# A two-stage network on one core: the experts' weight units in halves of a chunk, the unit table ahead of the branch

## The chip, the cores and the metric

One core of one Trainium2 chip runs the whole program in one launch. The metric is the device time of one execution in microseconds; lower is better. The median of three runs is compared.

## The reference

Two blocks run one after the other on 256 tokens of width 1024, in fp32. The first is two hybrid layers (a recurrent mixer beside dilated attention, then a dense network). The second is a pooling layer with a gated network and a sparse-attention layer with a mixture of experts. The change lies in the last part, the mixture of eight experts with two chosen for each token:

```python
def moe_ffn(x, router, w_gu, w_down):
    logits = (xt @ router).astype(jnp.float32)
    top_v, top_i = lax.top_k(logits, TOP_K)              # TOP_K = 2
    w = jax.nn.softmax(top_v, axis=-1)
    combine = jnp.einsum('tk,tke->te', w, jax.nn.one_hot(top_i, N_EXPERTS))
    for e in range(N_EXPERTS):                           # 8, hidden width 3584
        y = y + combine[:, e:e + 1] * swiglu(xt, w_gu[e], w_down[e])
```

## The kernel before

**Units.** All weights stream from HBM in units of 128 x 2048 fp32, 1 MB each, in a fixed order. An expert has 42 of them: seven chunks of 512 hidden columns, each with two `up`, two `gate` (the halves i = 0 and 1 of the 1024 input rows) and two `down` units. SyncE (SP) issues the transfers one after another (L3604). In the experts' part they go into a ring of six slots, four in `ring` and two in `AR`. The transfer of a unit waits until the unit six before it has given its slot back.

**Two sides.** Once the router has counted the tokens, a flag chooses between two programs (`all_experts`). In this trace the second side runs, `stages_*`: four stages of two experts each. Of the experts in order of their count, stage s takes the s-th largest (w = 0, "great", up to 128 tokens) and the s-th smallest (w = 1, "few"). `FEW` gives the few tokens: 32 and 32 in stage 0, where the great expert's tokens above 128 also run the few way, and 64 for w = 1 in stages 1 to 3. A stage is 84 units.

**The great way.** Each unit is split: ScalarE (ACT) writes an fp32r copy to `HI` (`part_hi`, L2741), VectorE (DVE) the rest to `LO` (`part_lo`, L2748). There are three buffers of each. TensorE (PE) runs three products for each pair of tiles: hi by hi, lo by hi, hi by lo (L548). **The few way** takes the raw fp32 unit from its slot with the tokens as the stationary operand, two or four groups of them side by side (L2802 for up and gate, L2848 for down). A great unit gives its slot back when `LO` is made (`early`, stages 1 to 3) or when PE's few products have read it (stage 0); a few unit when PE has read it.

**A chunk.** Up goes through Silu on ACT into `GREAT` (L3046), DVE multiplies the gate (L3412), PE turns the result (L2814), ACT and DVE split it into `HTH` and `HTL` (L3073, L3419), and the down products follow. The few rows are evicted to `FEWS` (L3056), turned (L2821), and made into `HSF` (L3082, L3426). In the second half of a chunk's walk, PE also gathers the next stage's tokens (`stage_fetch_tensor`, L2920), four times in a stage.

**The order.** Each engine walks v = 0 to 13 in a stage, v = 2c + w: for chunk c first the great expert's up and gate units, then the few expert's. The down units of chunk c - 1 follow the columns of chunk c of the same expert. At a stage's start `put_back_tensor` (L2933, L2942) returns the former stage's result; DVE adds it to `YA` (L3444) and makes the next weights of the lists (L3405).

**Ahead of the branch.** SP reads the numbers of the first four expert units from `order`. From the fifth on it waits for `TABLE`, which `table_vector` (L3278, twelve small operations of DVE, the first at L3287, the last at L3301) works out from the sorted experts and from `PLAN`, a constant that holds the order of `stage_units`. Two units are split before the branch (`AHEAD`). PE starts the stages when all of this is done. The few tokens of stage 0 are fetched behind the first two `up` units (`fetch_few_tensor`, L2911).

**Names in the change.** `next_unit` takes the next unit of the order, `great_rows` and `few_rows` are the down products, `great_cols` and `few_cols` the up and gate ones, `stage_slots` makes the one-hot `ONE` by which tokens are fetched, `residue` (L3016) copies the scaled input to `YA`, `first_root` (L775) makes ACT load the table of Sqrt.

Of the kernel before, what the change touches and what calls it, by code (L numbers as in the profile page):

```python
# [366 lines left out]
def stage_units(s):  # L367


    units = []  # L370
    for v in range(14):
        c, w = divmod(v, 2)
        ups = [(p, i) for i in range(2) for p in ("up", "gate")]
        if (s, v) == (0, 0):
            ups = [(p, i) for p in ("up", "gate") for i in range(2)]
        units += [(w, p, c, i) for p, i in ups]
        if c:
            units += [(w, "down", c - 1, i) for i in range(2)]
    return units + [(w, "down", 6, i) for w in range(2) for i in range(2)]
# [7 lines left out]
def build(nc, d, out, tables):  # L387
    at, cons_cols, units, place = tables
    dense = len(units) - N_EXP * d["experts"].shape[1]
    with ExitStack() as ctx:  # L390
# [2131 lines left out]
        GREAT = A(4096, 512)  # L2522
        FEWS = two(A(4608, 1024))
        HSF = two(A(5632, 512))
        XF = A(6144, 1024).rearrange("p (b k s) -> p b k s", b=2, k=KB)
        YG, YF = A(7168, 1024), two(A(8192, 1024))
        LISTS = A(9216, 768).rearrange("p (a s) -> p a s", a=3)
        ONE = two(A(9984, 384))
        WT = A(10368, 768).rearrange("p (t a s) -> p t a s", t=2, a=3)
        SEQ, TWO = A(3712, 336)[0:1, :], A(4096, 336)[0:1, :]  # L2530
        PLAN = C("mask_a")[0:1, 0:252]
# [278 lines left out]
        def great_turn(e, s, c):  # L2810
            bank = banks.take(e, s, "turn", c)
            e.wait_ge(*v_bank.of(s, "gate", c))
            for j in range(4):
                ins = e.transpose(bank[:, tile(j)], GREAT[:, tile(j)], ident)  # L2814
            ins.then_inc(*filled.up(s, "turn", c))

        def few_turn_tensor(e, s, w, c):
            bank = banks.take(e, s, "turn few", w, c)
            e.wait_ge(*a_bank.of(s, "few", w, c))
            for b in range(FEW[s][w] // 16):  # L2820
                ins = e.transpose(bank[:, tile(b)], FEWS[:, w, tile(b)], ident)  # L2821
# [16 lines left out]
        def few_rows(e, s, w, c, i, u):  # L2838
# [6 lines left out]
            for k in range(2):  # L2845
                j = 2 * i + k
                for g in range(G):
                    ins = e.matmul(bank[g * n:(g + 1) * n, 0:m], lhsT=HSF[:, w, j * n:j * n + n],  # L2848
# [4 lines left out]
        def stage_rows(e, s, w, c):  # L2853
            if c == 0:
                if w == 0:
                    for nh in range(2):
                        banks.hold(e, BA[nh], "acc", s, nh)
                if FEW[s][w]:
                    banks.hold(e, BA[2 + w], "acc few", s, w)
            for i in range(2):  # L2860
                u = next_unit(e, s, w, "down", c, i)
                if w == 0:
                    great_rows(e, s, c, i, u)
                if FEW[s][w]:
                    few_rows(e, s, w, c, i, u)

        def stage_turn(e, s, w, c):
            if w == 0:
                great_turn(e, s, c)
            if FEW[s][w]:  # L2870
                few_turn_tensor(e, s, w, c)

        def stage_cols(e, s, w, c):
            if w:
                for i in range(2):
                    few_cols(e, s, 1, c, i)
            elif (s, c) == (0, 0):
                for i in range(2):
                    great_cols(e, s, "up", c, i)
                fetch_few_tensor(e)  # L2880
                for i in range(2):
                    great_cols(e, s, "gate", c, i)
                for i in range(2):
                    few_cols(e, s, 0, c, i)
# [77 lines left out]
        def stages_tensor(e):  # L2962
            begin_stages(e, (a_bank, a_done, v_bank, v_done))
            for s in range(STAGES):
                for v in range(14):
                    c, w = divmod(v, 2)
                    stage_cols(e, s, w, c)
                    if v == 0 and s:
                        put_back_tensor(e, s - 1)
                    if v == 1:  # L2970
                        lists_tensor(e, s)
                    if v >= 4 and v - 4 < 4 and s + 1 < STAGES:
                        stage_fetch_tensor(e, s + 1, v - 4)
# [701 lines left out]
```

## Time and profile before

| what | value |
|---|---|
| median of 3 runs | 2203.12 us (2197.28 to 2208.26) |
| profiled execution, its own time | 2201.22 us |
| its span | 2199.4 us |
| mean granted clock of TensorE | 0.964 |
| busy: PE, PE weight load, DVE, ACT | 91%, 68%, 55%, 44% of the span |
| read from HBM | 521.48 MB, 238 GB/s over the span |

The span is what the profile shows from the first to the last instruction. A granted clock of 1.0 is 2.4 GHz. Matmuls are pipelined and their ends are modelled, so a busy PE need not be a PE at its peak; the distance from start to start of two groups is the safer measure. In brackets behind a row of the timeline stands the idle time before it and what ended it.

### The profile page before, as it was taken

To read this page: it belongs to the slowest core of one execution; us is meant where nothing else is said; L and a number is where in the kernel's file an instruction comes from. 1 tells how busy PE (TensorE), PEld (TensorE's weight loads), DVE (VectorE), ACT (ScalarE), POOL (GpSimd) and SP (SyncE) were. 2 spreads that over 40 slices of the span, in tenths; PEclk is the share of its full clock that TensorE was granted. 3 is DMA by queue.
4 is the path that set the end of the run, shared out by engine and by line. 5 is a ranking of instruction groups with operands and counts; after the bars stand their busy time and mean duration, and the time that the engine had idled before them with its cause. 6 is when DMAs were issued, how large, how long until landed. Compare 5 with 4: busy or idle time off the path is not lost.

```text
span 2199.4 us, 27824 instructions
## 1 busy us (share of the span) xinstructions
PE 2011.3 (91%) x10836; PEld 1493.8 (68%) x10836; DVE 1199.1 (55%) x1356; ACT 964.2 (44%) x1139; POOL 20.9 (1%) x33
## 2 busy tenths in 40 slices
PE   8889999989999999999887878879999999999996
PEld 7667998776898788877765555546555656556553
DVE  5965555676655654576766434335445545445543
ACT  5454444555544443444552333334434434434433
POOL 0000000000000000000000000000000000000000
PEclk9989999999999999998898999989999999999998
DMA  7414554431655455543003678888999889989995
GB/s 272 144 49 158 182 184 153 160 137 58 230 184 189 134 200 192 179 146 101 21 1 136 249 311 309 318 338 332 381 379 415 358 354 376 412 363 396 412 413 212
DMA packets 74666, 524.42 MB, mean 238 GB/s; under 512 B 8768, under 2 KB 9216, under 8 KB 12192
## 3 DMA queue, kind: packets, MB, share of 16 engines
q1 hardware_dynamic: 71712, 511.64, 59.9%
q0 software_dynamic: 2816, 10.93, 1.5%
q8 instruction: 88, 1.44, 0.3%
q14 instruction: 50, 0.41, 0.1%
HBM read 521.48 MB, written 1.05 MB: 238 GB/s over the span
## 4 chain that ended last, share of the span: by engine, by line
PE 68%; DVE 14%; ACT 8%; DMA 5%; issue 5%; SPq 0%; DVEq 0%; ACTq 0%
PE psum L548 51%; PE psum L2802 7%; DMA ring<-in_experts 5%; DVE LO L2748 4%; ACT HI L2741 3%; PE psum L2848 2%; DVE AR L1710 1%; ACT HI L531 1%; PE psum L924 1%; PE psum L987 1%; ACT AR L953 1%; DVE AR L941 1%; PE psum L748 1%; PE psum L2920 1%; DVE SML L945 1%
## 5 line engine op out<-in xcount | busy, mean ns | idle before, releaser
L548 PE MATMUL psum<-HI,XT 128*128 128x512 f32 (+1 forms) x2080 | 536.0, 401 | 54.3 <-ACT HI L2741 22.9
L548 PEld LDWEIGHTS psum<-HI,XT 128*128 128x128 f32 x2080 | 395.5, 195 | 169.2 <-ACT HI L2741 32.8
L539 DVE TENSOR_TENSOR LO<-ring,HI 128x2048 fp32r<-128x2048 f32 (+1 forms) x157 | 346.8, 2215 | 281.6 <-ACT HI L531 281.6
L2748 DVE TENSOR_TENSOR LO<-ring,HI 128x2048 fp32r<-128x2048 f32 x118 | 269.3, 2289 | 396.5 <-ACT HI L2741 395.3
L531 ACT ACTIVATE HI<-ring 128x2048 fp32r<-128x2048 f32 (+1 forms) x157 | 289.7, 1850 | 229.8 <-PE psum L548 229.5
L2741 ACT ACTIVATE HI<-ring 128x2048 fp32r<-128x2048 f32 x118 | 224.4, 1908 | 371.6 <-DMA ring<-in_experts 371.6
L548 PE MATMUL psum<-LO,XT 128*128 128x512 f32 (+1 forms) x1040 | 283.6, 395 | 2.1 <-DVE LO L2748 1.2
L548 PE MATMUL psum<-HI,HTH 128*128 128x512 f32 x568 | 232.0, 408 | 28.5 <-ACT HI L2741 21.1
L548 PEld LDWEIGHTS psum<-LO,XT 128*128 128x128 f32 x1040 | 197.2, 194 | 51.8 <-DVE LO L2748 13.1
L548 PE MATMUL psum<-HI,HTL 128*128 128x512 f32 x568 | 228.1, 402 | 0.0
L548 PE MATMUL psum<-LO,HTH 128*128 128x512 f32 x568 | 158.7, 402 | 14.2 <-DVE LO L2748 14.2
L548 PEld LDWEIGHTS psum<-HI,HTH 128*128 128x128 f32 x568 | 109.6, 193 | 56.9 <-ACT HI L2741 23.5
L548 PEld LDWEIGHTS psum<-LO,HTH 128*128 128x128 f32 x568 | 108.0, 193 | 45.9 <-DVE LO L2748 24.1
L548 PE MATMUL psum<-XT,HI 128*128 128x256 f32 (+3 forms) x1088 | 136.4, 283 | 2.2 <-ACT AR L1105 1.5
L548 PEld LDWEIGHTS psum<-XT,HI 128*128 128x128 f32 (+3 forms) x1088 | 132.0, 187 | 6.2 <-ACT AR L1105 2.3
L548 PEld LDWEIGHTS psum<-HI,HTL 128*128 128x128 f32 x568 | 110.5, 195 | 22.2
L2802 PE MATMUL psum<-ring,AR 128*32 128x256 f32 (+1 forms) x816 | 106.8, 479 | 4.6 <-DMA ring<-in_experts 4.6
L2748 DVE TENSOR_TENSOR LO<-AR,HI 128x2048 fp32r<-128x2048 f32 x48 | 108.8, 2288 | 2.5 <-ACT HI L2741 2.4
L2802 PE MATMUL psum<-AR 128*32 128x256 f32 (+1 forms) x752 | 100.8, 476 | 0.8 <-DVE AR L3444 0.8
L2741 ACT ACTIVATE HI<-AR 128x2048 fp32r<-128x2048 f32 x48 | 91.2, 1914 | 12.4 <-DMA AR<-in_experts 11.2
L2848 PE MATMUL psum<-ring,AR 128*32 128x256 f32 (+1 forms) x704 | 93.5, 476 | 0.3 <-DMA ring<-in_experts 0.2
L2802 PEld LDWEIGHTS psum<-ring,AR 128*32 128x32 f32 (+1 forms) x816 | 38.2, 123 | 60.8 <-issue 52.4
(316 smaller groups left out, 1833.4 us busy)
## 6 DMA issues: line engine op xcount, KB each, us to landing
ring<-in_experts SPq DMA_DIRECT2D x224, 1024.0 KB, 8.2
ring<-in_dense SPq DMA_DIRECT2D x149, 1024.0 KB, 4.8
AR<-in_experts SPq DMA_DIRECT2D x112, 1024.0 KB, 8.9
bcs<-in_ln_g POOLq DMA_DIRECT2D x4, 512.0 KB, 4.4
bcs<-in_ln_b POOLq DMA_DIRECT2D x4, 512.0 KB, 5.2
bcs<-in_norm_g POOLq DMA_DIRECT2D x3, 512.0 KB, 3.9
cons<-in_cons POOLq DMA_DIRECT2D x1, 1317.0 KB, 8.0
X<-in_x SPq DMA_DIRECT2D x2, 512.0 KB, 4.2
```

The lines of the kernel that those rows point to most:

```text
L531: e.activation(HI[:, h:h + m], slot(u), ACT.Copy).then_inc(*high.up(u))
L539: e.tensor_tensor(LO[:, h:h + m], slot(u), HI[:, h:h + m].bitcast(F32), ALU.subtract).then_inc(*(freed if u in early else low).up(u))
L548: ins = e.matmul(out_ap, lhsT=a, rhs=b, start=start and n == 0, stop=stop and n == len(pairs) - 1)
L748: ins = e.transpose(bank[:, j * P:(j + 1) * P], src(k0 + j), ident)
L924: e.matmul(bank[:, 0:2 * nk], lhsT=a.qT[:, b, tile(qt)], rhs=a.kz(kind, b)[:, :, 0:nk], start=True, stop=True).then_inc(*filled.up(a.name, ...
L941: e.scalar_tensor_tensor(w3, banks.get(a.name, "s", n)[:, 0:2 * nk].rearrange("p (h k) -> p h k", h=2), 0.125, bc3(a.mask[:, qt, 0:nk], 2, ...
L945: e.tensor_reduce(nm, w3, AX.X, ALU.max, negate=True).then_inc(*v_done.up(a.name, "max", n))
L953: e.activation(w3[:, h, :], w3[:, h, :], ACT.Exp, bias=nm[:, h:h + 1], accum_out=l[:, 2 * b + h:2 * b + h + 1]).then_inc(*a_done.up(a.name ...
L2741: e.activation(HI[:, h:h + UNIT], slot(u), ACT.Copy).then_inc(*high.up(*split(u)))
L2748: e.tensor_tensor(LO[:, h:h + UNIT], slot(u), HI[:, h:h + UNIT].bitcast(F32), ALU.subtract).then_inc(*(freed.up(u) if u in early else low. ...
L2802: ins = e.matmul(bank[g * n:(g + 1) * n, 0:m], lhsT=XF[:, s % 2, 4 * i + k, at:at + n], rhs=raw[:, k, col:col + m], start=i == 0 and k == ...
L2848: ins = e.matmul(bank[g * n:(g + 1) * n, 0:m], lhsT=HSF[:, w, j * n:j * n + n], rhs=raw[:, k, g * m:g * m + m], start=(c, i, k) == (0, 0, ...
```

## The change

- `stage_units`: in a chunk the units go by halves i: up and gate of the great expert, up and gate of the few one, then the same for i = 1. Then the down units of chunk c - 2 (before: c - 1), for each half great and few.
- `GREAT`, `FEWS` and `HSF` have two buffers each, chosen by the chunk's parity, and the waits look two chunks back.
- The engines walk c = 0 to 6 instead of v = 0 to 13. The turn of chunk c - 1 and the rows of chunk c - 2 follow the columns of chunk c; two rows are left for a stage's end. Lists are turned at c = 1 (stage 0: c = 0), `residue` stands at c = 1, the next stage's slots at c = 1.
- `table_vector`, the slots of stage 0 and `fetch_few_tensor` with ACT's copy of it stand ahead of the branch; ACT loads the table of Silu there. `PLAN` holds two orders, for stage 0 and for the others.
- `first_root` at the end no longer waits for DVE.

```diff
@@ stage_units
-    for v in range(14):
-        c, w = divmod(v, 2)
-        ups = [(p, i) for i in range(2) for p in ("up", "gate")]
-        if (s, v) == (0, 0):
-            ups = [(p, i) for p in ("up", "gate") for i in range(2)]
-        units += [(w, p, c, i) for p, i in ups]
-        if c:
-            units += [(w, "down", c - 1, i) for i in range(2)]
-    return units + [(w, "down", 6, i) for w in range(2) for i in range(2)]
+    for c in range(9):
+        if (s, c) == (0, 0):
+            units += [(0, p, c, i) for p in ("up", "gate") for i in range(2)]
+            units += [(1, p, c, i) for i in range(2) for p in ("up", "gate")]
+        elif c < 7:
+            units += [(w, p, c, i) for i in range(2) for w in range(2) for p in ("up", "gate")]
+        if c >= 2:
+            units += [(w, "down", c - 2, i) for i in range(2) for w in range(2)]
+    return units
@@ stage_rows (PE)
+            for i in range(2):
+                u = next_unit(e, s, 0, "down", c, i)
+                great_rows(e, s, c, i, u)
+                if FEW[s][0]:
+                    few_rows(e, s, 0, c, i, u)
+                few_rows(e, s, 1, c, i, next_unit(e, s, 1, "down", c, i))
@@ stage_cols (PE)
                 for i in range(2):
                     for part in ("up", "gate"):
                         great_cols(e, s, part, c, i)
                     if FEW[s][0]:
                         few_cols(e, s, 0, c, i)
+                    few_cols(e, s, 1, c, i)
@@ stages_tensor
+                for c in range(7):
+                    stage_cols(e, s, c)
+                    if c == 0 and s:
+                        put_back_tensor(e, s - 1)
+                    if c == (1 if s else 0):
+                        lists_tensor(e, s)
+                    if 2 <= c < 6 and s + 1 < STAGES:
+                        stage_fetch_tensor(e, s + 1, c - 2)
+                    if c >= 1:
+                        stage_turn(e, s, c - 1)
+                    if c >= 2:
+                        stage_rows(e, s, c - 2)
+                stage_turn(e, s, 6)
+                stage_rows(e, s, 5)
+                stage_rows(e, s, 6)
@@ experts_tensor
             fetch_first_tensor(e)
+            fetch_few_tensor(e)
             e.wait_ge(*v_done.of("many"))
@@ stages_scalar
+                for c in range(7):
+                    if c == 0 and s:
+                        few_out_scalar(e, s - 1, 1)
+                    part_hi(e, 2 if c == 0 else 3)
+                    great_up_scalar(e, s, c)
+                    for w in range(2):
+                        if FEW[s][w]:
+                            few_cols_scalar(e, s, w, c)
+                    if c == (1 if s else 0):
+                        lists_scalar(e, s)
+                    if (s, c) == (0, 1):
+                        residue(e, 1)
+                    if 2 <= c < 6 and s + 1 < STAGES:
+                        stage_fetched_scalar(e, s + 1, c - 2)
+                    if c >= 2:
+                        part_hi(e)
+                    if c >= 1:
+                        stage_turn_scalar(e, s, c - 1)
+                    part_hi(e, 2 if c >= 2 else 1)
+                stage_turn_scalar(e, s, 6)
+                part_hi(e, 3)
                 great_out_scalar(e, s)
                 few_out_scalar(e, s, 0)
                 part_hi(e, 2)
@@ stages_vector
-            stage_slots(e, 0)
+                for c in range(7):
+                    part_lo(e, 2 if c == 0 else 3)
+                    great_gate_vector(e, s, c)
+                    if c == 0:
                         if s:
                             put_back_vector(e, s - 1)
                         stage_weights(e, s)
+                    if 2 <= c < 6 and s + 1 < STAGES:
+                        stage_fetched_vector(e, s + 1, c - 2)
+                    if c >= 2:
+                        part_lo(e)
+                    if c >= 1:
+                        stage_turn_vector(e, s, c - 1)
+                    if c == 1 and s + 1 < STAGES:
+                        stage_slots(e, s + 1)
+                    part_lo(e, 2 if c >= 2 else 1)
@@ experts_vector
             route_vector(e)
+            table_vector(e)
+            first_lo(e, 0)
+            first_lo(e, 1)
+            stage_slots(e, 0)
+            first_lo(e, 2)
+            first_lo(e, 3)
+            split_lo(e)
             shares_vector(e)
+            split_lo(e, AHEAD - 1)
@@ experts_scalar
+            e.activation(sm(1, "root"), EPS[:, 0:1], ACT.Silu).then_inc(*a_done.up())
             for kp in range(4):
                 first_hi(e, kp)
-            split_hi(e, AHEAD)
+            split_hi(e)
+            e.wait_ge(*filled.of("fetch", 0, 0))
+            e.wait_ge(*a_order.last)
+            e.activation(XF[:, 0], ...)
+            split_hi(e, AHEAD - 1)
...
-            begin(e, ("end", "sides"), (a_bank, a_done, v_bank, v_done))
+            begin(e, ("end", "sides"), (a_bank, a_done))
             first_root(e)
+            begin(e, ("end", "sides"), (v_bank, v_done))
```

## Rows read from the trace of the kernel before

**Rows 1.** The page, bandwidth in 40 equal slices of the span

```profile
GB/s 272 144 49 158 182 184 153 160 137 58 230 184 189 134 200 192 179 146 101 21 1 136 249 311 309 318 338 332 381 379 415 358 354 376 412 363 396 412 413 212
```

**Rows 2.** Windows of stages 0 to 3 and one stretch; last columns: clock, DMA share, GB/s

```profile
1199.16:1491.55 292.39, 241.16 (x1974) 161.58 (x1975) 108.63 (x89) 100.71 (x101) 0.00 (x0) 0.92 0.77 300
1491.55:1722.53 230.98, 217.07 (x981) 135.12 (x981) 112.81 (x80) 96.86 (x83) 0.00 (x0) 0.99 0.94 384
1722.53:1957.50 234.97, 220.99 (x967) 137.45 (x966) 113.08 (x80) 97.48 (x83) 0.00 (x0) 0.98 0.93 376
1957.50:2180.21 222.71, 211.11 (x932) 128.97 (x930) 108.95 (x71) 91.88 (x73) 0.00 (x0) 0.99 0.92 378
...
1650.00:1700.00 50.00, 47.75 (x210) 30.76 (x210) 28.16 (x18) 22.55 (x17) 0.00 (x0) 1.00 1.01 420
```

**Rows 3.** Waits of SP's DMA queue, 1180 to 2200: total us, times, longest

```profile
SPq L3604 <- PE psum L2802: 269.1, 63, 20.5
```

**Rows 4.** Timeline, a chunk of stage 0 (start us, us, engine, line)

```profile
1305.81 1.07 PE L2848 MATMUL psum<-ring,AR 128*32 128x256 f32 x16
...
1308.42 1.91 PE L2802 MATMUL psum<-AR 128*32 128x256 f32 x32
1310.26 1.57 PE L2920 MATMUL psum<-AR,X 128*128 128x192 f32 x8
...
1312.41 1.94 PE L2848 MATMUL psum<-ring,AR 128*32 128x256 f32 x32
...
1315.23 1.91 ACT L2741 ACTIVATE HI<-ring 128x2048 fp32r<-128x2048 f32 x1 [16.03 <-DMA ring<-in_experts]
1317.04 0.36 ACT L3056 ACTIVATE AR<-psum 128x256 f32<-128x256 f32 x1
1317.17 2.29 DVE L2748 TENSOR_TENSOR LO<-ring,HI 128x2048 fp32r<-128x2048 f32 x1 [15.22 <-ACT HI L2741]
1317.46 2.13 PE L548 MATMUL psum<-HI,XT 128*128 128x512 f32 x8 [3.11 <-ACT AR L3056]
...
1346.78 1.07 PE L2848 MATMUL psum<-ring,AR 128*32 128x256 f32 x16
```

**Rows 5.** Timeline, a chunk of stage 2: few pairs, great units

```profile
1901.52 3.65 PE L2802 MATMUL psum<-ring,AR 128*64 128x512 f32 x16
...
1905.01 3.60 PE L2802 MATMUL psum<-AR 128*64 128x512 f32 x16
...
1919.42 2.03 PE L548 MATMUL psum<-HI,XT 128*128 128x512 f32 x8
...
1922.22 2.03 PE L548 MATMUL psum<-HI,XT 128*128 128x512 f32 x8
```

**Rows 6.** Timeline, the start of the stages

```profile
1194.31 0.29 DVE L3287 SCALAR_TENSOR_TENSOR AR<-cons,AR 1x84 f32<-1x84 f32 x1
...
1199.16 3.75 PE L548 MATMUL psum<-HI,XT 128*128 128x512 f32 x8 [11.32 <-DVE cons L3301]
1199.65 1.44 SPq L3604 DMA_DIRECT2D AR<-in_experts  x2
...
1206.66 3.68 PE L2911 MATMUL psum<-AR,X 128*128 128x64 f32 x32
...
1212.89 3.36 PE L548 MATMUL psum<-HI,XT 128*128 128x512 f32 x8 [2.54 <-ACT HI L2741]
...
1275.09 2.15 ACT L3016 ACTIVATE AR<-X 128x1024 f32<-128x1024 f32 x2
```

**Rows 7.** Timeline, the start of stage 2, behind the put-back

```profile
1740.63 3.65 PE L2802 MATMUL psum<-AR 128*64 128x512 f32 x16
...
1742.97 1.26 DVE L3405 TENSOR_SCALAR AR<-AR 128x128 f32<-128x128 f32 x4
```

**Rows 8.** Timeline, the end of the kernel

```profile
2187.91 1.28 ACT L775 ACT_TABLE_LOAD   x1 [6.93 <-DVE X L3372]
```

**Rows 9.** Timeline, the end of stage 2, behind a wait of PE

```profile
1948.63 0.63 PE L548 MATMUL psum<-HI,HTL 128*128 128x512 f32 x1
```

More of the change, by code:

```diff
@@ L2819, in few_turn_tensor @@
             e.wait_ge(*a_bank.of(s, "few", w, c))
+            few = few_rows_of(s, w, c)
             for b in range(FEW[s][w] // 16):
[L2821 removed]
+                ins = e.transpose(bank[:, tile(b)], few[:, tile(b)], ident)
             ins.then_inc(*filled.up(s, "turn few", w, c))
@@ L3063, in few_halves, with stage_turn_scalar @@
             bank = banks.get(s, "turn few", w, c)[:, 0:nb * P].rearrange("p (b g s) -> p b g s", b=nb, s=n)
[L3064 to L3082 removed]
+            return HSF[w][:, c % 2, 0:4 * n].rearrange("p (g b s) -> p b g s", g=gh, s=n), bank[:, :, 0:gh], bank[:, :, gh:]
+        def stage_turn_scalar(e, s, c):
+            e.wait_ge(*filled.of(s, "turn", c))
+            if c >= 2:
+                signal, *event = great_ready(s, spot[s, 0, "down", c - 2, 1])
+                e.wait_ge(*signal.of(*event))
+            e.wait_ge(*a_order.last)
+            e.activation(HTH[:, c % 2, 0:4, 0:P],
+                         banks.get(s, "turn", c).rearrange("p (j s) -> p j s", j=4),
+                         ACT.Copy).then_inc(*a_done.up(s, "turn", c))
+            for w in range(2):
+                if FEW[s][w]:
+                    h, up, _ = few_halves(s, w, c)
+                    e.wait_ge(*filled.of(s, "turn few", w, c))
+                    if c >= 2:
+                        e.wait_ge(*used.of(spot[s, w, "down", c - 2, 1]))
+                    e.wait_ge(*a_order.last)
+                    e.activation(h, up, ACT.Silu).then_inc(*a_done.up(s, "silu", w, c))
         def lists_scalar(e, s):
@@ L3281, in table_vector @@
             by = TO[0:1, 1, :]
-            great, few, place_in = [PLAN[:, i * 84:i * 84 + 84] for i in range(3)]
             e.wait_ge(s_plan, 16)
             for s in range(STAGES):
+                great, few, place_in = [PLAN[:, i * 84:i * 84 + 84] for i in ((3, 4, 5) if s else (0, 1, 2))]
                 turn = TWO[:, s * 84:s * 84 + 84]
@@ L3343, in expert_vector @@
         def expert_vector(e, x):
-            begin(e, ("end", x - 1), (v_bank, v_done))
+            begin(e, ("end", x - 1), (v_bank, v_done, a_bank, a_done))
             hf, use, kinds = x % 2, f"moe{x}", KINDS[x]
@@ L3493, in experts_vector @@
             route_vector(e)
-            shares_vector(e)
-            for kp in range(4):
-                first_lo(e, kp)
-            split_lo(e, AHEAD)
-            e.wait_ge(*v_done.of("many"))
-            table_vector(e)
+            table_vector(e)
[5 more added lines that the diff above has]
+            split_lo(e)
+            shares_vector(e)
+            split_lo(e, AHEAD - 1)
             for s in (v_bank, v_done):
@@ L3652, in arrange @@
     first = place["moe0", "up", 0, 0]
-    turns = [(w, place["moe0", part, c, i] - first) for w, part, c, i in stage_units(1)]
-    arrays["plan"] = np.array([[42 * (w == 0) for w, _ in turns] + [42 * (w == 1) for w, _ in turns]
-                               + [j for _, j in turns]], np.float32)
+    turns = [[(w, place["moe0", part, c, i] - first) for w, part, c, i in stage_units(s)] for s in range(2)]
+    arrays["plan"] = np.array([sum([[42 * (w == 0) for w, _ in t] + [42 * (w == 1) for w, _ in t]
+                                    + [j for _, j in t] for t in turns], [])], np.float32)
     arrays["gib"] = a["gate_i_b"].reshape(16)
```

196 lines of the change are left out of this document (58 added, 138 removed).

## The prediction

> **What bounds the kernel now.** I read the page's slices first: bandwidth falls to nearly nothing before the mixture of experts and then climbs from some 300 to over 400 GB/s [rows 1]. That part runs from 1199 to 2180 us, 981 of 2199. Then the same time by stage [rows 2]: stage 0 takes 292.4 us, stages 1 to 3 take 231.0, 235.0 and 222.7. All four read the same 84 units of 1 MB. At the 420 GB/s of the best stretch [rows 2] a unit takes 1.0486/0.420 = 2.5 us, so a stage can't be shorter than 210 us. Stage 0 is 82 us above that floor, with DMA at 77% and the clock at 0.92; the others are 13 to 25 us above it, with PE busy most of the time. So the question is what starves stage 0.
>
> The queue's own waits say it: SP waits longest for the few tokens' column products [rows 3]. Few units keep their ring slot until TensorE has read them, and so do the great ones in stage 0. The timeline of a chunk of stage 0 [rows 4] shows the result. Six units of the few block cost PE only 1305.81 to about 1314.3; the next six must come through six slots that were freed late, so ACT stands 16.03 us idle for DMA, and PE 3.11 us before the next great product, whose LO ends only at 1319.46. From 1305.81 to the same product of the next chunk at 1346.78 it is 41 us, against 30 us of DMA. A great block (PE slower than DMA) and a few block (PE faster than DMA) alternate by six units, which is the whole ring.
>
> **PE's own work.** Great unit: 1922.22-1919.42 = 2.80 us. Few pair of 64 tokens: 1905.01-1901.52 = 3.49 [rows 5]. Few pair of 32: 1310.26-1308.42 = 1.84; a few down unit of 32 is 1.07 by its row, with a modelled end, and start to start nearer 0.95; fetch and the turns of great and one few together 1312.41-1310.26 = 2.15, which I split as 1.4 and 0.75; with the second few the turns are about 1.1 [rows 4]. A chunk of stage 0 is then 6x2.80 + 4x1.84 + 4x0.95 + 1.1 = 29.1, with a fetch 30.5. In stages 1 to 3 it is 16.8 + 3x3.49 + 1.2 = 28.5, with a fetch 29.9. PE's floor and DMA's (30) are nearly equal: only the order can bring them near it.
>
> **The change, part by part.**
>
> *Order by halves.* Units now come great, great, few, few (PE 9.1 us of work in stages 1 to 3, 10 us of DMA), then down great, few, great, few. I laid out the frees of the six slots along PE's order. In stage 0 a chunk frees units 0,1 at +7.5 us, 2,3 at +9.5, 4,5 at +17, 6,7 at +19, and the downs between; every load then lands at least 4 us before PE needs it, and DMA idles 1 to 3 us a chunk. The DMA wait goes. In stages 1 to 3 the slack is also positive.
>
> *What is late next.* On ACT the HI copy of the first down unit is queued behind the few eviction (and the fetched copies), which wait for PE's last few column product. From that end: eviction about 0.6 (0.36 for 32 tokens), HI 1.91, then LO 2.29 [rows 4]. PE has only the turns (1.2) to do meanwhile; with a fetch the whole moves by 1.4 on both sides. PE so waits about 2.5-1.2 = 1.4 for HI and, its eight HI products taking 1.9, 0.45 more for LO: 1.9 a chunk for chunks 2 to 6. Behind it, d1 and the next `up` come in time. In chunk 1 the next `up` is queued behind the eviction, lists, and the turn copies: about 3 us, and in stage 0 behind the residue too, 2.15 [rows 6]: 4.6.
>
> *More switches between fp32r and fp32.* Two round trips more a chunk in stages 1 to 3, none in stage 0. No row shows a switch by itself. Bounds are 0 and 0.5 us a trip (a pair of 32 takes 1.84 where 1.73 is its least in this trace, so about 0.1 is lost at one edge); I take 0.25, 0.5 a chunk.
>
> *Stage ends.* The put-back now stands ahead of chunk 1's first great unit, which needs the LO that DVE makes after four additions and the weights; before, a few block of 7 us covered them [rows 7]. The weights end at 1744.2, LO 2.3 later is 1746.5; PE ended the put-back at about 1739.9 and could go on when the first bank is empty, about 0.8 after its present start at 1740.63, and has 1.9 of HI products: 3.2 lost, with 0.8+0.8 of bank waits; the great eviction ahead of the next stage's HI costs 1.8.
>
> *Table, slots and fetch in front.* Before: two `up` units start at 1199.16, the fetch (3.68) and a wait stand between them and the gates at 1212.89; SP's units 4 and 5 wait for the table until 1199.65 [rows 6]. The table's twelve operations begin at 1194.31, and PE starts when the last ends: 4.6 us. After, by estimate: DVE ends its route when SP gets the order (1182); table 4.6, slots 1.8, four first_lo 2.8 and a split 2.3 make the first LO about 1194; the fetch runs on PE from 1190 to 1194, ACT copies it and splits unit 1 by 1196.8, DVE by 1199.1. PE begins at about 1199.4, the same; but the gates follow at 1206.7 (6 us sooner), and units 4, 5 have landed. Units 6 up still wait for the first few products, so DMA stands idle from about 1197 to 1214.
>
> *Table loads.* The Silu set is loaded earlier (hidden), the Sqrt set before the wait for DVE: 1.28 less at the end [rows 8].
>
> **The sum, stage 0 after.** Chunk 0: two ups 7.5 (1206.66-1199.16), gates 5.6, few 7.3, wait for unit 7 about 3.4: 23.8. Wait for chunk 1's first HI 3.4. Chunk 1: columns 18.6, turns 1.1, wait 4.6: 24.3. Chunk 2: 18.6+1.4+1.1+1.9+9.4 = 32.4. Chunks 3 to 5: 97.2. Chunk 6: 31.0. The tail (turn, two rows): 1.1+18.8 = 19.9. Sum 232.0; two falls of the clock, 2 us each as in [rows 9] (0.63 for a product, some 0.2 more from start to start, some ten of them), make 236. Before 292.4: **-56**.
>
> Stages 1 to 3 after: 42x2.80 + 21x3.49 + 7x1.2 + put-back 5.7 + lists 0.5 + four fetches 5.4 = 211; waits 1.8+0.8+4.0+3.0+5x1.9 = 19.1; switches 3.5: 234 each, 228 without fetches (stage 3). Before 231, 235, 222.7: **+7**. Start 0, end -1.3. Total -50: span 2149, and with the 1.8 us that lie around the span (2201.2 against 2199.4) **2151**. The profiled run lies 0.1% under the median 2203.1, so I take 2151 for the median too.
>
> Of the clock, the row shows products at half rate, 1.2 GHz, behind a wait of PE at the end of stage 2 [rows 9]. The Trainium skill, "TensorE: Matmul & The Clock Gate", section "HAM oscillation — how this bites in real kernels", says that waits for DMA between groups of matmuls can bring the slow clock back in every turn of a loop. This trace agrees for stage 0 (0.92) and not for stages 1 to 3 (0.98 to 0.99), where chunks have waits too. By that rule the new HI wait could cost a slow start in each chunk; see the fourth case.
>
> **Rivals.** (1) As summed: 2151, from 2130 to 2172; chance 0.55. (2) *The DMA floor is reached.* If the HI wait is covered (ACT's queue runs earlier than I think, for the evictions start 0.1 after PE's modelled end), 20 chunks save 1.9: 2113. For it: DMA share 1.01 in a stretch now. Against: ACT's order is fixed. Below, the bound is DMA from 1214 on: 330x2.5 = 825, 2039 and 20 of tail, 2060. Chance 0.22. (3) *The wait only moves.* If slots freed one or two units at a time don't keep DMA fed, a stage 0 chunk stays at 37 instead of 32.4, 5x4.6 = 23 more, and the others lose 1 a chunk, 15: 2189. For it: SP's longest wait is for few products [rows 3], and these still hold slots. Chance 0.15. (4) *Slower.* The one mechanism: the HI wait in chunks 2 to 6 (20 of them) makes the clock fall each time, so that both great down units and the next block run at half rate; 24 starts x 0.2 = 4.8 a chunk, 96 in all: 2247. It decides from (2214-2151)/20 = 3.1 us a chunk. Against: stages 1 to 3 have waits of PE in each chunk now and stand at 0.98 to 0.99 [rows 2]. Chance 0.08.
>
> **Numbers.** 2151; range 2108 to 2190, holding (1), most of (2) and (3). A difference under 0.5% (11 us) can't be told from none here. Faster by more: 0.55+0.22+0.10 = 0.87; within: 0.05; slower: 0.08.
>
> **What would show it.** Stage 0 at 230 to 245 us and DMA share over 0.9; ACT's wait for DMA (16 us a chunk) gone; PE waiting for HI from ACT about 1.5 us once a chunk ahead of the down products; stages 1 to 3 nearly unchanged; the gates of chunk 0 starting 6 us sooner. Wrong would be the forecast if stages 1 to 3 move by more than 10 us each, or if stage 0 stays over 255.

## The result: 0.65% faster, about a quarter of the forecast

| | before | after |
|---|---|---|
| median, us | 2203.12 (2197.28 to 2209.61, 5 runs) | 2189.28 (2186.8 to 2194.1, 5 runs) |
| ratio | | 0.9935, interval 0.9912 to 0.9957 |
| profiled run: time, span | 2201.22, 2199.4 | 2186.8, 2184.1 |
| start of stage 0 | 1199.16 | 1202.79 |
| stages 0 to 3 | 292.4, 231.0, 234.7, 223.0 | 247.4, 242.0, 241.2, 232.6 |

The kernel is 13.8 us faster where 52 were forecast. 2189 lies just inside the range (2108 to 2190), on the number of the third case, but not by that case's mechanism: that it lies inside is luck. A stage is read from its first great product to that of the next one; stage 3 ends where the last put-back begins. In the spans: stage 0 gives back 45.0 us and stages 1 to 3 take 27.1 of them (11.0, 6.5, 9.6); the start costs 1.5, the part ahead, where the code is the same, 2.1, and the end gives 1.1.

The windows of the four stages of after, one a row (us; busy time of PE, PEld, DVE, ACT, POOL; clock, DMA share, GB/s), answer to [rows 2]:

```profile
1202.80:1450.20 247.40, 222.25 (x1943) 151.76 (x1943) 110.67 (x84) 101.80 (x99) 0.00 (x0) 0.95 0.86 347
1450.20:1692.20 242.00, 222.60 (x981) 133.35 (x981) 113.83 (x80) 97.91 (x83) 0.00 (x0) 0.99 0.93 367
1692.20:1933.30 241.10, 222.72 (x964) 133.63 (x964) 113.60 (x79) 98.08 (x83) 0.00 (x0) 0.99 0.93 366
1933.30:2165.90 232.60, 216.03 (x932) 127.21 (x932) 111.34 (x71) 93.65 (x73) 0.00 (x0) 0.99 0.90 361
```

PE's busy time in stage 0 falls from 241 to 222 (the clock rises from 0.92 to 0.95), its idle time from 51 to 25. In stage 1 the idle time rises from 14 to 19, and the busy time by 5.5 at an unchanged clock. So there are two losses to explain there: waits, and more time in the products themselves.

A chunk of stages 1 to 3 in the timeline of PE, after (start us, us, engine, line; what ended the idle time before it in brackets):

```profile
1539.96 2.12 PE L548 MATMUL psum<-HI,XT 128*128 128x512 f32 x8
1541.92 1.09 PE L548 MATMUL psum<-LO,XT 128*128 128x512 f32 x4
1542.85 2.03 PE L548 MATMUL psum<-HI,XT 128*128 128x512 f32 x8
1544.72 1.10 PE L548 MATMUL psum<-LO,XT 128*128 128x512 f32 x4
1545.75 3.65 PE L2802 MATMUL psum<-ring,AR 128*64 128x512 f32 x16
```

Great, great, few pair repeat from 1539.96; the few pair ends where the next HI row starts, at 1549.33. That is 9.37 us where the forecast had 2x2.80+3.49 = 9.09. The turn to the other kind of product costs 0.28 a round trip, spread over its edges (the great units take 2.89 and 2.90 in place of 2.80 [rows 5], the few pair 3.58 in place of 3.49).

The start of a stage and the waits of a chunk, after, PE and DVE from the timeline:

```profile
1475.92 3.06 DVE L3446 TENSOR_TENSOR AR<-AR,psum 128x512 f32<-128x512 f32 x4 [9.26 <-PE psum L2945]
...
1479.02 1.25 DVE L3406 TENSOR_SCALAR AR<-AR 128x128 f32<-128x128 f32 x4
...
1482.52 2.08 PE L548 MATMUL psum<-LO,XT 128*128 128x512 f32 x4 [3.72 <-DVE LO L2748]
1484.39 3.62 PE L548 MATMUL psum<-HI,XT 128*128 128x512 f32 x8
...
1506.45 2.10 PE L548 MATMUL psum<-HI,XT 128*128 128x512 f32 x8 [3.01 <-ACT HI L2741]
...
1529.83 0.50 PE L548 MATMUL psum<-HI,HTH 128*128 128x512 f32 x1 [1.71 <-ACT HI L2741]
...
1532.15 1.19 PE L548 MATMUL psum<-LO,HTH 128*128 128x512 f32 x4 [0.22 <-DVE LO L2748]
```

All three waits of the forecast are there: behind the put-back (additions, weights, then LO), 3.72 and eight products at half rate behind it (3.62 where 2.03 is usual; the granted clock from 1482.5 to 1488 is 0.50); ahead of chunk 2, 3.01; ahead of the down products of each chunk, 1.71 and 0.22.

The table of waits of PE after, from 1180 on (total us, times, longest):

```profile
PE psum L548 <- ACT HI L2741: 53.8, 29, 5.0
PE psum L548 <- DVE LO L2748: 16.6, 28, 3.8
PE psum L2802 <- DMA ring<-in_experts: 5.8, 1, 5.8
```

and ACT's own waits for DMA in stage 0, first after (1202 to 1450), then before (1199 to 1491):

```profile
ACT HI L2741 <- DMA ring<-in_experts: 40.9, 17, 6.4
ACT HI L2741 <- DMA AR<-in_experts: 19.9, 9, 3.1
```

```profile
ACT HI L2741 <- DMA ring<-in_experts: 104.7, 8, 16.9
```

ACT no longer stands 16 us for DMA [rows 4]; its longest such wait is 6.4, and all of them in stage 0 make 61 us in place of 106 (with the 1.4 of before for the slots in `AR`).

The queue of SP still waits most for the few tokens' column products, and more than in [rows 3], but less of it reaches the engines now: ACT waits 61 us in place of 106, and PE itself waits for a transfer once, 5.8 us:

```profile
SPq L3603 <- PE psum L2802: 334.0, 57, 26.6
```

The page's bandwidth row, against [rows 1]: it passes 370 in slice 25, where before's did in slice 29.

```profile
GB/s 274 145 49 144 189 176 155 172 135 48 223 194 192 125 209 183 186 154 101 40 1 135 228 342 395 373 409 298 380 372 406 316 354 386 391 356 346 395 403 223
```

The start of stage 0, against [rows 6]:

```profile
1192.71 7.06 PE L2914 MATMUL psum<-AR,X 128*128 128x64 f32 x32 [4.51 <-DVE AR L3388]
1202.79 3.75 PE L548 MATMUL psum<-HI,XT 128*128 128x512 f32 x8 [3.01 <-ACT HI L531]
...
1210.90 2.03 PE L548 MATMUL psum<-HI,XT 128*128 128x512 f32 x8
...
1227.74 3.64 PE L2802 MATMUL psum<-ring,AR 128*32 128x256 f32 x32 [5.76 <-DMA ring<-in_experts]
```

The fetch now stands ahead of the first unit and runs at half rate (7.06 us for 3.68, at a granted clock of 0.50); ScalarE's copy and the first HI wait for it. The gates follow the start by 8.1 us, not 13.7.

### The profile page after: what moved, and what is told of

Its sections match the earlier page's. It is cut to its first block, busy times and chain, and to the rows that moved or that the text cites. A ratio compares the mean times of both kernels' runs of the same rounds, so it can differ in the third digit from the quotient of the medians.

```text
span 2184.1 us, 27826 instructions
## 1 busy us (share of the span) xinstructions
PE 2014.8 (92%) x10836; PEld 1485.2 (68%) x10836; DVE 1204.8 (55%) x1356; ACT 971.2 (44%) x1140; POOL 21.0 (1%) x33
## 4 chain that ended last, share of the span: by engine, by line
PE 76%; DVE 13%; ACT 7%; issue 3%; DMA 1%; DVEq 0%; SPq 0%; ACTq 0%
PE psum L548 54%; PE psum L2802 9%; PE psum L2853 4%; DVE LO L2748 3%; ACT HI L2741 2%; DVE AR L1710 1%; PE psum L924 1%; PE psum L987 1%; PE psum L2923 1%; ACT HI L531 1%; PE psum L2102 1%; DMA ring<-in_experts 1%; PE psum L729 1%; PE psum L748 1%; DVE AR L941 1%
## 5 line engine op out<-in xcount | busy, mean ns | idle before, releaser
L531 ACT ACTIVATE HI<-ring 128x2048 fp32r<-128x2048 f32 (+1 forms) x157 | 289.7, 1849 | 230.1 <-PE psum L548 229.6
L2748 DVE TENSOR_TENSOR LO<-ring,HI 128x2048 fp32r<-128x2048 f32 x112 | 255.4, 2290 | 217.3 <-ACT HI L2741 215.5
L2741 ACT ACTIVATE HI<-ring 128x2048 fp32r<-128x2048 f32 x112 | 213.1, 1909 | 168.1 <-DMA ring<-in_experts 148.6
L548 PE MATMUL psum<-HI,HTL 128*128 128x512 f32 x568 | 222.1, 391 | 0.0
L2748 DVE TENSOR_TENSOR LO<-AR,HI 128x2048 fp32r<-128x2048 f32 x54 | 123.1, 2291 | 50.0 <-ACT HI L2741 50.0
L2741 ACT ACTIVATE HI<-AR 128x2048 fp32r<-128x2048 f32 x54 | 102.9, 1914 | 74.1 <-DMA AR<-in_experts 70.5
L2802 PE MATMUL psum<-ring,AR 128*32 128x256 f32 (+1 forms) x896 | 119.8, 483 | 5.8 <-DMA ring<-in_experts 5.8
L3059 ACT ACTIVATE AR<-psum 128x512 f32<-128x512 f32 (+1 forms) x35 | 17.9, 512 | 174.5 <-PE psum L2802 174.5
L2853 PE MATMUL psum<-ring,AR 128*32 128x256 f32 (+1 forms) x672 | 92.9, 477 | 0.0
L2802 PE MATMUL psum<-AR 128*32 128x256 f32 (+1 forms) x672 | 88.8, 474 | 0.0
```

The source lines that it names most:

```text
L531: e.activation(HI[:, h:h + m], slot(u), ACT.Copy).then_inc(*high.up(u))
L548: ins = e.matmul(out_ap, lhsT=a, rhs=b, start=start and n == 0, stop=stop and n == len(pairs) - 1)
L2741: e.activation(HI[:, h:h + UNIT], slot(u), ACT.Copy).then_inc(*high.up(*split(u)))
L2748: e.tensor_tensor(LO[:, h:h + UNIT], slot(u), HI[:, h:h + UNIT].bitcast(F32), ALU.subtract).then_inc(*(freed.up(u) if u in early else low. ...
L2802: ins = e.matmul(bank[g * n:(g + 1) * n, 0:m], lhsT=XF[:, s % 2, 4 * i + k, at:at + n], rhs=raw[:, k, col:col + m], start=i == 0 and k == ...
L2853: ins = e.matmul(bank[g * n:(g + 1) * n, 0:m], lhsT=HSF[w][:, c % 2, j * n:j * n + n], rhs=raw[:, k, g * m:g * m + m], start=(c, i, k) == ...
```

## The experiments

Every stage length below is read as in the table above, from the first great product of a stage to that of the next.

### Each part alone

`front_only` is before with the table, the slots, the fetch and the table load ahead of the experts' branch:

```diff
             fetch_first_tensor(e)
+            fetch_few_tensor(e)
...
-                fetch_few_tensor(e)
```

> The kernel before with the table, the slots of stage 0, the few tokens' fetch and the early table load of Silu ahead of the branch; the order of the units stays. Theory A (the order made the gain, and its own costs ate most of it): PE starts the stages 1 to 2 us later as in the changed kernel, the gates 4 us sooner, and the total moves by +1 to -5 us, that is 2198 to 2204. Theory B (the front made the gain of 14 us): 2187 to 2192.

Measured: 2197.05 against 2201.59, ratio 0.9975 (0.9947 to 1.0003); stages 287.3, 231.5, 231.8, 221.7. That is 1 us under theory A's range and far from B's. The front alone can't be told from nothing by its time; stage 0 is 5.1 shorter.

`order_only` is after with that part put back. The order alone:

```diff
             fetch_first_tensor(e)
-            fetch_few_tensor(e)
...
+                fetch_few_tensor(e)
```

> The changed kernel with the table, the slots, the fetch and the table load back where they were: the new order of units alone. Theory A: nearly the whole gain, 2187 to 2196. Theory B: no gain, 2200 or more. Stage 0 at 247 to 255 us, stages 1 to 3 at 242, 241 and 233 as in the changed kernel.

Measured: 2194.16, ratio 0.9969 (0.9953 to 0.9985); stages 254.9, 242.2, 241.2, 232.6. The order alone makes stage 0 37.5 shorter and has all of the loss in stages 1 to 3, which are those of after to 0.2 us: theory A. The front makes stage 0 another 7.5 shorter.

### Is it the bytes?

`half_before` and `half_after` move half of each expert unit from the fifth on:

```diff
-                e.dma_start(slot(u), src).then_inc(s_ring[i], 16)
+                dst = slot(u)
+                if u >= dense + 4:
+                    dst, src = dst[:, 0:UNIT // 2], src[:, 0:UNIT // 2]
+                e.dma_start(dst, src).then_inc(s_ring[i], 16)
```

> The kernel before in which each transfer of an expert's unit from the fifth on brings only half of its columns (the other half of the slot keeps old values; everything else runs unchanged). Theory A: stage 0 loses its DMA waits and falls from 292 to 245 or so, stages 1 to 3 from 231, 235 and 223 to about 220 each, the total to 2110 to 2135. Theory C (stage 0 isn't starved by DMA but bound by the chain of ACT, DVE and PE): stage 0 stays over 280.

> The changed kernel with the same halved transfers. Theory A (DMA no longer binds; PE's waits for HI and LO and the changes between the two kinds of products do): stage 0 falls by the first waits for units, 5 to 10 us, stages 1 to 3 by less than 3 each, the total to 2170 to 2180. Theory D (fine alternation still doesn't feed the ring): each stage falls by 10 us or more, the total to 2145 or less.

Measured, one run each: before 2184.04, stages 284.0, 226.0, 225.0, 215.1; after 2180.91, stages 244.9, 242.1, 242.4, 232.7. After doesn't feel DMA in stages 1 to 3 at all, so their 27 us are not DMA's. Before was the surprise (theory A had 245 us for its stage 0): half the bytes take only 8.4 us off it, and ACT still stands as long (the timeline of before with half transfers):

```profile
1327.30 1.91 ACT L2741 ACTIVATE HI<-ring 128x2048 fp32r<-128x2048 f32 x1 [15.62 <-DMA ring<-in_experts]
...
1329.53 2.62 PE L548 MATMUL psum<-HI,XT 128*128 128x512 f32 x8 [2.73 <-ACT AR L3056]
```

So bandwidth did not starve stage 0. `small_before` cuts the transfers to a sixteenth (`UNIT // 16` in the same edit), to part the landing time from the time of issue.

> The kernel before, with every expert weight transfer from the fifth on cut to its first sixteenth (the products then run on data that is wrong). Theory (stage 0 of before is held by the time at which ring slots are given back, for ScalarE stands idle for a transfer that can't be issued before TensorE has done the few tokens' products): with transfers that take almost nothing, stage 0 still lasts over 265 us (284 with half transfers, 292 with whole ones), and ScalarE still waits 10 us or more a chunk for DMA. Rival (it is the time from issue to landing that holds it, 4.9 us with half transfers): stage 0 falls by 35 us against the half transfers, to 250 or less.

Measured: stages 255.3, 225.5, 225.3, 214.1. Neither theory alone: stage 0 falls by another 28.7, which is near the rival's 35, and still keeps waits of 10.40 and 11.43 us of ACT, as the theory said. The timeline of before with a sixteenth, and its DMA issues of stage 0 (KB each, median us from issue to landing):

```profile
1295.85 1.91 PE L2802 MATMUL psum<-ring,AR 128*32 128x256 f32 x32
...
1299.86 1.91 ACT L2741 ACTIVATE HI<-ring 128x2048 fp32r<-128x2048 f32 x1 [10.40 <-DMA ring<-in_experts]
```

```profile
ring<-in_experts SPq DMA_DIRECT2D x46, 64.0 KB, 1.9
```

The landing (median, for the slots in `ring`, from 1240 to 1440) is 7.0 us with whole transfers in stage 0 of before, 5.0 with half ones, 1.9 with these. Of the 37.1 us between 292.4 and 255.3, 8.4 go with the first half of the bytes and 28.7 with the rest of the bytes and of the landing time; the two shrink together, so these runs don't part them. But the new order alone, with whole transfers, brings stage 0 as far (254.9 in `order_only`) as transfers of 1.9 us do with the old one. What stays of ACT's wait fits the time at which TensorE gives a slot back: the few pair that starts at 1295.85 is read by 1297.6, where the next one starts, and 1.9 us of landing behind it make 1299.5.

The Trainium skill, "DMA: Bandwidth & Descriptors", section "Anatomy of one DMA — SWDGE (gpsimd) path", puts a fixed cost of about 2.0 us on a transfer, most of it the wait for the receipt at its end. The row of 1.9 us for 64 KB agrees in size, though these are issued by SP's queue.

### The waits in stages 1 to 3

`hi_ahead` takes away the wait ahead of the down products, in chunks 2 to 6: ACT splits the first down unit ahead of the few tokens' evictions, and DVE makes its LO ahead of the fetched tiles.

```diff
                     great_up_scalar(e, s, c)
+                    if c >= 2:
+                        part_hi(e)
                     for w in range(2):
...
-                    if c >= 2:
-                        part_hi(e)
```

> The changed kernel; in chunks 2 to 6 ACT splits the first down unit (HI) ahead of the few evictions, and DVE its LO ahead of the fetched tokens. Theory A: PE's wait of 1.7 + 0.2 us ahead of the down products goes in 20 chunks, up to 38 us less than the changed kernel's 2189: 2151 to 2160; a chunk goes from 33.05 to about 31.2 with a fetch and from 31.5 to 30 without. Theory D (DMA binds as soon as PE's wait goes, because 12 units take 30 us and slots come free late): a chunk stays at 32.5 or more, 2175 to 2189.

Measured: 2155.91 against 2202.61, ratio 0.9779 (0.9745 to 0.9813); 33 us under after. Stages 244.2, 230.0, 228.9, 224.5. A chunk with a fetch in stages 1 to 3 is 30.60 in place of 33.06: the wait was worth 2.45, not 1.9 (theory A, and 0.6 us a chunk better than it). In stage 0 the same edit gives only 3.2.

`lo_c0` takes away the wait behind the put-back: DVE makes chunk 1's LO ahead of the additions and the weights.

```diff
                     great_gate_vector(e, s, c)
+                    if c == 0 and s:
+                        part_lo(e)
...
-                    part_lo(e, 2 if c >= 2 else 1)
+                    if c or not s:
+                        part_lo(e, 2 if c >= 2 else 1)
```

> The changed kernel; at the start of stages 1 to 3 DVE makes chunk 1's first LO ahead of the put-back's four additions and the weights. Theory A: PE's wait of 3.7 us for LO goes at three stage starts, and with it the slow clock behind it (about 2.6 us more each): 15 to 19 us less, 2170 to 2175. Theory E (the wait only moves: the additions come later and hold the banks): no change, 2186 to 2192.

Measured: 2173.38, ratio 0.9876 (0.9839 to 0.9913); 16 us under after. Stages 246.4, 237.8, 235.8, 228.3: 4.2, 5.4 and 4.3 less in stages 1 to 3. The wait was 3.7; the rest is the clock behind it. The slow clock can move on: in stage 1 chunk 1 gets 5.3 shorter and chunk 2 1.1 longer, for there the products behind the unchanged wait of 3.01 now run slowly (3.52 for 2.10).

`warm` puts nine idle products ahead of the few fetch:

```diff
             fetch_first_tensor(e)
+            idle(e, 9)
             fetch_few_tensor(e)
```

> The changed kernel with nine idle products on PE between the first fetch and the few tokens' fetch. Theory A: the fetch runs at the full clock, 3.7 us instead of 7.1, and the stages start 2 to 3.4 us sooner: 2186. Rival: ACT and DVE bound the start of the stages anyway, no change.

Measured: 2187.62, ratio 0.9933 (0.9911 to 0.9956). It can't be told from after. The fetch did run at the full clock (3.68 us), but the stages began no sooner by it: they start 19.5 us behind the first product of L2626, which stands ahead of the fetch, where after has 18.8. So something else sets the start, as the rival said; that it is ScalarE and VectorE is not shown, for the profile names no releaser of PE's 3.85 us there.

### The turns between the kinds of products

`down_group` runs the down products of a chunk as great, great, few, few:

```diff
+            us = [[next_unit(e, s, w, "down", c, i) for w in range(2)] for i in range(2)]
             for i in range(2):
-                u = next_unit(e, s, 0, "down", c, i)
-                great_rows(e, s, c, i, u)
-                if FEW[s][0]:
-                    few_rows(e, s, 0, c, i, u)
-                few_rows(e, s, 1, c, i, next_unit(e, s, 1, "down", c, i))
+                great_rows(e, s, c, i, us[i][0])
+            for w in range(2):
+                for i in range(2):
+                    if FEW[s][w]:
+                        few_rows(e, s, w, c, i, us[i][w])
```

> The changed kernel; PE runs the down products of a chunk as great, great, few, few instead of great, few, great, few, with the units' order unchanged. Theory A (each return from fp32 to fp32r products costs about 0.28 us): one trip less in 28 chunks, 8 us less: 2181. Theory F (the changes cost nothing; the chunk's length is all waits): no change, 2187 to 2191; slower if the few slots held longer starve DMA.

Measured: 2207.59, ratio 1.003 (1.001 to 1.005), so 18 us over after. Stages 260.4, 241.7, 244.3, 236.5. A trip less a chunk, and slower: in stage 0 the few slots come back later, and ACT stands for the transfer behind it (its timeline):

```profile
1306.28 1.91 ACT L2741 ACTIVATE HI<-ring 128x2048 fp32r<-128x2048 f32 x1 [9.09 <-DMA ring<-in_experts]
...
1308.25 2.13 PE L548 MATMUL psum<-HI,XT 128*128 128x512 f32 x8 [1.90 <-ACT HI L2741]
```

`half_group` is the same with half transfers, to take DMA out of it.

> The kernel after with half transfers (products on data that is wrong in half of each unit) and with the down products of a half chunk run great, great, few, few in place of great, few, great, few. With DMA out of the way the grouped order shows only what the change between the two kinds of products costs: if each round trip costs 0.28 us, a chunk of stages 1 to 3 loses one trip, 7 x 0.28 = 2 us a stage: 240 us against 242.1, 242.4, 232.7 with half transfers and the alternating order. If a trip costs nothing, they stay within 0.5 us. If grouping makes the slots late even with half transfers, stage 0 (244.9) grows by 5 or more, as it did by 13 with whole transfers.

Measured: stages 247.0, 241.8, 240.4, 233.3, against 244.9, 242.1, 242.4, 232.7. The 2 us a stage don't show: a chunk with a fetch takes 33.30 in place of 33.07. (Stage 2's 2.0 lies mostly in its chunk 2, where the ungrouped run had a slow clock.) Stage 0 grows by 2.1 and not by 13, so with whole transfers it was the late slots. The timeline of PE with half transfers and grouped downs says where they went:

```profile
1532.44 0.50 PE L548 MATMUL psum<-HI,HTH 128*128 128x512 f32 x1 [1.71 <-ACT HI L2741]
...
1534.77 1.21 PE L548 MATMUL psum<-LO,HTH 128*128 128x512 f32 x4 [0.22 <-DVE LO L2748]
...
1538.10 1.20 PE L548 MATMUL psum<-LO,HTH 128*128 128x512 f32 x4 [0.27 <-DVE LO L2748]
1539.22 3.65 PE L2853 MATMUL psum<-ring,AR 128*64 128x512 f32 x16
1542.81 2.14 PE L548 MATMUL psum<-HI,XT 128*128 128x512 f32 x8
```

The few products take 3.59 for both where each alone takes 1.87 (1564.69 to 1566.56 with half transfers, ungrouped), so 0.15 is saved there; but the second great unit now follows the first at once and waits 0.27 for its LO. The down part takes 10.37 in place of 10.13. So in a chunk what one trip less saved went into the wait for VectorE. Where nothing waits, at the end of a stage, the price shows: two great and two few down units at the end of stage 1 take 9.70 us in turn (first two rows, `half_after`) and 9.29 grouped (last two, `half_group`), 0.41 for one trip.

```profile
1669.82 0.50 PE L548 MATMUL psum<-HI,HTH 128*128 128x512 f32 x1
...
1679.52 0.50 PE L548 MATMUL psum<-HI,HTH 128*128 128x512 f32 x1
```

```profile
1685.12 0.50 PE L548 MATMUL psum<-HI,HTH 128*128 128x512 f32 x1
...
1694.41 2.13 PE L548 MATMUL psum<-HI,XT 128*128 128x512 f32 x8
```

### All of it

`all` has the early splits in every chunk, in chunks 0 and 1 too, and the idle products; `half_all` is `all` with half transfers.

```diff
                     great_up_scalar(e, s, c)
+                    part_hi(e)
...
                     great_gate_vector(e, s, c)
+                    part_lo(e)
```

> The three remedies together and in every chunk: ScalarE splits the first down unit ahead of the few tokens' evictions, VectorE splits it ahead of the fetched copies, the put-back's additions and the weights, and nine idle products warm TensorE ahead of the first few fetch. Theory (the waits for the split are what stages 1 to 3 gained too little by, and they add up): 33 us as with the early splits in chunks 2 to 6, 16 as with the early split at the start of a stage, 3 a stage for chunk 1, some 2 for the warm start, 60 in all, against 2189: 2130, with stages 1 to 3 at 222 to 226 us. Rival (the remedies overlap, for each lets the same DMA or PE floor show): no further than 2150, with stages 1 to 3 at 229 or more and ScalarE waiting for DMA where it now splits early.

> The three remedies together, with half transfers (products on data that is wrong in half of each unit). If PE's own work and the splits bound the remedied kernel, its stages are as long as with whole transfers, within 2 us. If DMA bounds it there, they are shorter here by 3 us or more each: stages 1 to 3 at 220 us or under.

Measured: `all` 2130.87 against 2201.27, ratio 0.9689 (0.9666 to 0.9712), 58 us under after: the remedies add up. Stages 247.4, 221.8, 221.0, 217.0. `half_all`, one run: 2111.78, stages 230.1, 221.8, 221.0, 214.3. (The profiled run of `all` is 11 us over its median; its stage 0 starts at 1214.77, so that lies ahead of the stages.) Windows of three chunks of stage 0 and three of stage 1 of `all`:

```profile
1306.20:1340.00 33.80, 31.40 (x285) 21.28 (x281) 16.12 (x12) 14.58 (x14) 0.00 (x0) 1.00 0.97 380
1340.00:1374.70 34.70, 32.20 (x285) 21.12 (x281) 15.75 (x12) 14.56 (x14) 0.00 (x0) 1.00 0.91 365
1374.70:1407.60 32.90, 31.64 (x281) 21.19 (x281) 16.34 (x12) 14.58 (x14) 0.00 (x0) 1.00 0.96 385
1541.40:1572.00 30.60, 30.60 (x138) 18.71 (x136) 15.39 (x11) 14.23 (x12) 0.00 (x0) 1.00 1.00 410
1572.00:1602.60 30.60, 30.60 (x138) 18.71 (x136) 15.76 (x10) 13.89 (x12) 0.00 (x0) 1.00 1.00 409
1602.60:1633.20 30.60, 30.60 (x138) 18.71 (x136) 16.17 (x11) 14.58 (x13) 0.00 (x0) 1.00 1.00 412
```

In stages 1 and 2 PE is busy all of a chunk, and half transfers change nothing: 30.6 us is PE's floor for a chunk with a fetch. DMA is at its own there too or close to it: without a fetch, in stage 3, `all` takes 29.8 a chunk at 420 to 422 GB/s, and `half_all` 29.24. In stage 0 half transfers take 17.3 us off: there the transfers bind, at 365 to 385 GB/s and a DMA share of 0.91 to 0.97 (half transfers also land sooner, so bytes and landing time are not parted); with them its chunks are 30.57. That is the likely reason why `hi_ahead` gave only 3.2 us in stage 0, that the transfers were next behind PE's wait; it was not run with half transfers.

## Why the forecast was wrong

The forecast's span was 2149, the measured one 2184.1: 35 us. Stages 1 to 3 make 19.8 of it, stage 0 11.4, the start and the part ahead 3.6, the end 0.2.

**The step that failed: stages 1 to 3, "+7", measured +27.1.** The sum (234 us a stage, 228 in the last) was too small in two of its terms: the switches between the kinds of products (3.5 a stage) and what a wait costs (1.9 a chunk, 3.2 behind the put-back). `all` parts them. Without the waits it removes, the forecast's sum for the three stages is 696 less 3x(3.2+3.0+5x1.9) = 648.9; `all` takes 659.8, 10.9 more. Of these, 3.0 are waits (PE stands idle for 13.2 us in `all`, where the sum kept 10.2) and 7.9 PE's own work. And after takes 715.8, 56.0 more than `all`, where the waits were put at 47.1: 9 too small. The idle time itself was forecast well: after's gaps of PE in these stages sum to 19.9, 18.4 and 17.6 us, 55.9 in all, for 57.3. What the sum had too small is the time of the products, around the turns and around the waits.

- *Own work.* The sum was added up from products at their least spacing (2.80, 3.49). A turn between fp32r and fp32 was put at 0.25 and measured at 0.28, but only the two extra trips of a chunk were counted. The spacings [rows 5] came from inside blocks, so the two trips that before had already were in no term: four trips cost 1.1 a chunk, not 0.5, which is 13 over the 21 chunks. (The turns L2814 and L2826 were put at 1.2 a chunk and take about 0.8, which gives back some 8; the remaining 3 weren't traced further.) The sum then stood against before's *measured* stages, which hold their trips, so a gain was set against them that wasn't there. Before's own timeline, not shown until now, has the check in it. A chunk of stage 1 without a fetch:

```profile
1618.53 2.14 PE L548 MATMUL psum<-HI,XT 128*128 128x512 f32 x8
...
1648.11 2.13 PE L548 MATMUL psum<-HI,XT 128*128 128x512 f32 x8
```

  It takes 29.58; the forecast's terms make it 28.5. Of the 1.1 between them 0.75 is a wait for LO, and 0.36 is what the two trips take beyond what the turns were put too dear.
- *Waits.* Over the three stages the early HI gives back 32.4 where 28.5 was put down: the wait costs 2.45 a chunk (1.71, 0.22, and some 0.5 until the products flow again), not 1.9, less where DMA is next (stage 3). The early LO gives 13.9 for 9.6: the wait is 3.7, not 3.2, with half-rate products behind it. The rest, chunk 1, is 9.7 for 9.0.

**Stage 0, "-56", measured -45.0.** From chunk to chunk after takes 32.6, 26.4, 35.1, then three times 33.08, then 54.1, against 27.2, 24.3, 32.4, 32.4 and 50.9: 15.4 more, less the 4 put down for the clock. A third of it is in chunk 0, where PE waits 5.8 for DMA, not 3.4. The clock was low at four places, which cost 7.6 by the starts, where the forecast had 5.9: two falls of 2 us, and 1.9 in the 7.5 of the first two units. They are a great unit of 5.25, 4.43 and 4.88 where 2.90 is usual, and a few pair of 3.58 for 1.84.

**The reading of stage 0 was half right.** That slots freed late make ACT wait was right; "41 us against 30 us of DMA" suggested a bandwidth floor near by, and the smaller transfers show that before's stage 0 was held by the order of release and the landing time behind it. The order by halves removed just that: ACT's longest wait for DMA went from 16.9 to 6.4 us.

**The rivals.** (2), the DMA floor: not in after; the transfers bind `all` in stage 0, but at about 33.8 us a chunk, more than the 30 that 420 GB/s would give. (3) gives the measured 2189 by another way: its chunk was to stay at 37, and it is 33.08; what it expected of stages 1 to 3 (5 each) was nearer than the forecast, but their loss isn't for slots, as `half_after` shows. (4), a clock that falls in each chunk: no. The window of a chunk of after stands at 1.00 with the 1.71 us wait in it:

```profile
1573.00:1606.10 33.10, 31.16 (x139) 18.67 (x137) 15.89 (x11) 13.99 (x12) 0.00 (x0) 1.00 0.96 373
```

The 3.01 once a stage is followed by products of full speed (2.10) in stages 1 and 3, and by slow ones in stage 2 (the granted clock from 1746.6 to 1752.1 is 0.69); behind the 3.72 they ran at 1.2 GHz (0.50):

```profile
1746.60 3.02 PE L548 MATMUL psum<-HI,XT 128*128 128x512 f32 x8 [3.01 <-ACT HI L2741]
```

The Trainium skill, "TensorE: Matmul & The Clock Gate", section "HAM oscillation — how this bites in real kernels", tells of waits for DMA that bring the slow clock back in each turn of a loop. Here it came back at four places of stage 0, behind the put-backs and at that one place of stage 2, and not in the chunk loop, whose waits are of 1.71 us.

**What held.** The gates of chunk 0 follow the start 5.6 us sooner (6 was forecast), though the start itself lies 3.6 later; the end gave 1.1 of 1.3; ACT's 16 us waits are gone; the three new waits stand where they were put. Of the signs that the forecast named, three failed: stage 0 is 247.4 and not 230 to 245, its DMA share 0.86 and not over 0.9, and stage 1 moved by 11.0, over the 10 that it named as a sign of being wrong (stages 2 and 3 by 6.5 and 9.6).

Left open: why the transfers of stage 0 in `all` run at 365 to 385 GB/s where stage 1 reaches 410, with six slots in both. One difference in the kernel is that in stage 0 a great unit keeps its slot until the few products have read it. No run tests it, and SP's waits for the few column products are much alike in the two stretches (39.8 of 101 us, 33.2 of 92).

## What to carry over

Before a sum of parts is set against a measured stage, make the same sum for the kernel before and see that it gives the measured stage: here it gives 28.5 us for a chunk that took 29.58, and sends one to look for the wait and the turns in between. Where an order alternates between two kinds of work, the queue of every helper engine must be re-ordered with it: the split of the next unit belongs ahead of the eviction that waits, and this alone was worth more (33 us) than the change itself. "ACT waits for DMA" is not yet a lack of bandwidth: halve the transfers and see how much of the stage goes (here 8.4 of 292 us).

## Unexpected of the hardware

- A round trip between fp32r and fp32 products on TensorE cost 0.28 us (9.37 for 9.09), spread over the units next to it, and 0.41 (9.70 for 9.29) where one trip was taken out of four down units.
- With several in flight, a 1 MB transfer took 7.0 us (slots in `ring`) and 8.3 (in `AR`) from issue to landing in before's stage 0 and 8.5 and 9.1 in after's, 512 KB 5.0 and 5.8, 64 KB 1.9: far from proportional to its size.
- The same wait of 3.01 us of TensorE ahead of chunk 2, in stages 1 to 3 of `after`, `half_after`, `order_only`, `hi_ahead`, `lo_c0`, `warm`, `down_group` and `half_group`, was followed by full-speed products (2.10 for eight) in 15 cases of 24 and by slower ones (2.58 to 3.76) in 9, with nearly the same products ahead of it. A stage can differ by some 1 us between two runs for that alone.
